# Hybrid attention decoder step on one core: when the dilated stage loads the next pair, turns its bounds and stores its output, and where two small steps sit in the sample stage

**Trace summary.** One profiled execution on the slowest core, in us unless ns is written; L12 is line 12 of the kernel. 1 busy time (PEld: TensorE's weight loads), 2 busy tenths in 40 slices (PEclk: granted clock), 3 DMA queues, 4 the chain that ended last, 5 costly groups with the idle time before them and its releaser, 6 DMA issues. The chain is left out here.

```text
span 3723.8 us, 50233 instructions
## 1 busy us (share of the span) xinstructions
PE 3505.0 (94%) x18196; PEld 2735.5 (73%) x18240; DVE 1486.1 (40%) x2873; ACT 980.2 (26%) x1424; POOL 1103.9 (30%) x1030
## 2 busy tenths in 40 slices
PE   7999999799997998899988899999998899999999
PEld 7987788455555776654436788888886788888888
DVE  2223333465536665243323344334333334433333
ACT  3323222255551222222223212211113311111111
POOL 1224366477774655512331100010001100000000
PEclk9999999899998998799998999999999999999999
DMA  5546767866655766389864111111114111111111
GB/s 196 191 160 211 238 196 224 207 164 195 191 171 140 202 184 174 122 346 337 304 209 136 57 46 51 56 51 45 45 56 139 53 46 46 45 43 36 40 39 62
DMA packets 303528, 507.60 MB, mean 136 GB/s; under 512 B 48850, under 2 KB 190676, under 8 KB 297940
## 3 DMA queue, kind: packets, MB, share of 16 engines
q1 hardware_dynamic: 266356, 370.29, 33.4%
q10 hardware_dynamic: 23032, 80.04, 6.4%
q0 software_dynamic: 13952, 54.80, 4.1%
HBM read 408.18 MB, written 164.50 MB: 154 GB/s over the span
## 5 line engine op out<-in xcount | busy, mean ns | idle before, releaser
L2919 DVE TENSOR_TENSOR fin_x<-mlp_y,fin_x 128x512 f32<-128x512 f32 x544 | 350.0, 685 | 750.1 <-PE mlp_y L2962 750.1
L2879 POOL TENSOR_TENSOR mlp_u<-fox_in_squares 128x1024 f32<-128x1024 f32 (+2 forms) x80 | 131.7, 1646 | 1334.7 <-ACT fox_in_squares L2820 1334.7
L2939 PE MATMUL mlp_u<-fin_h_hi,fin_w_hi 128*128 128x512 f32 (+2 forms) x1280 | 450.9, 352 | 14.0 <-PEq L55 14.0
L2940 PE MATMUL mlp_u<-fin_h_lo,fin_w_hi 128*128 128x512 f32 (+2 forms) x1280 | 450.8, 352 | 0.0
L2941 PE MATMUL mlp_u<-fin_h_hi,fin_w_lo 128*128 128x512 f32 (+2 forms) x1280 | 450.6, 352 | 0.0
L2962 PE MATMUL mlp_y<-fin_w_hi,mlp_u_lo 128*128 128x512 f32 x1088 | 425.1, 391 | 0.0
L674 PE MATMUL proj_z<-proj_w_lo,proj_x_hi 128*128 128x512 f32 (+1 forms) x816 | 303.5, 372 | 0.0
L673 PE MATMUL proj_z<-proj_w_hi,proj_x_hi 128*128 128x512 f32 (+1 forms) x748 | 281.4, 376 | 10.7 <-DVE proj_w_lo L518 10.7
L675 PE MATMUL proj_z<-proj_w_hi,proj_x_lo 128*128 128x512 f32 (+1 forms) x748 | 276.2, 369 | 0.0
L2939 PEld LDWEIGHTS mlp_u<-fin_h_hi,fin_w_hi 128*128 128x128 f32 x1280 | 241.3, 189 | 37.3 <-issue 14.5
L2940 PEld LDWEIGHTS mlp_u<-fin_h_lo,fin_w_hi 128*128 128x128 f32 x1280 | 241.3, 189 | 22.2
(11 more groups left out here) (290 smaller groups left out, 6778.3 us busy)
## 6 DMA issues: line engine op xcount, KB each, us to landing
samp_v_in<-in_cache_v POOLq DMA_DIRECT2D x128, 256.0 KB, 4.9
fin_w_raw<-in_w_up SPq DMA_DIRECT2D x64, 512.0 KB, 3.8
fin_w_raw<-in_w_down SPq DMA_DIRECT2D x64, 512.0 KB, 4.1
out_new_win_k<-in_win_k ACTq DMA_DIRECT2D x8, 4080.0 KB
out_new_win_v<-in_win_v ACTq DMA_DIRECT2D x8, 4080.0 KB
samp_k_in<-in_cache_k SPq DMA_DIRECT2D x80, 256.0 KB, 5.0
proj_x_hi<-scratch_xt SPq DMA_DIRECT2D x34, 512.0 KB, 4.8
proj_x_lo<-scratch_xt SPq DMA_DIRECT2D x34, 512.0 KB, 5.8
```

Of the source, the lines that this page charges most:

```text
L2919: dve.tensor_tensor(part, y_ps[(tiles * par + t) % 2][0:rows, q * D_G:(q + 1) * D_G], part, ALU.add).then_inc(y_added, 1)
L2939: pe.matmul(out, hi, h_hi[:, k, c0:c0 + n], start=(k == 0), stop=False)
L2940: pe.matmul(out, hi, h_lo[:, k, c0:c0 + n], start=False, stop=False)
```

**Starting point.**

| | before |
|---|---|
| time, median of 3 runs | 3733.39 us |
| the profiled execution, time / span | 3725.42 / 3723.8 us |
| TensorE busy, whole span | 3505.0 us (94%) |
| mean granted TensorE clock | 0.971 |
| TensorE busy, 1200 to 1300 us | 95.08 of 100 us |
| TensorE busy, 1400 to 1500 us | 88.10 of 100 us |
| VectorE busy, 1125 to 1200 us | 53.24 of 75 us |
| DMA share, 1570 to 1650 us | 0.95 |
| store of `o_sb`, issue to landing, min / median / max | 2.3 / 6.8 / 16.3 us |

**Task.**

```python
DILATED_PAIRS = ((128, 1), (512, 4), (2048, 16))

def _dilated_prompt(q, k, v):           # q, k, v: (1, 2048, 8 heads, 64)
    ...
    for (w, d) in DILATED_PAIRS:
        ...
        s = jnp.einsum('brnqhd,brnkhd->brnhqk', qr, kcat, preferred_element_type=jnp.float32) * scale
        s = jnp.where(valid[None, None, :, None], s, NEG_INF)
        m = s.max(-1)
        p = jnp.exp(s - m[..., None])
        l = p.sum(-1)
        o = jnp.einsum('brnhqk,brnkhd->brnqhd', p, vcat.astype(jnp.float32))
        ...
    return _combine(outs, lses)         # weights: softmax over the branches' log sums

def _fox_sample(q, k, v, logf, ck, cv, clogf, page_table):
    ...
    lf = clogf[page_table].astype(jnp.float32).reshape(db, n_pages * PAGE_SIZE, N_HEADS_A)
    r = lax.cumsum(lf, axis=1, reverse=True) - lf
    ...                                 # r is added to the scores against the cached keys
```

**Modification.** In the dilated stage the K and Q loads of the next pair are issued for all four macros before the loop that waits for V buffers, instead of inside it. Three turns move one step earlier: for the first pair macros 2 and 3 go from steps 4 and 8 to 3 and 7, for the others macro 3 from step 7 to 6. The output buffer `o_sb` has two slots instead of four. In the sample stage the two small groups of transposes move from slots 6 and 8 to 3 and 5, and what hangs on them moves along.

```diff
--- before.py
+++ after.py
@@ -1346,10 +1346,10 @@
             continue
         if pair + ahead == 0:
             counts = [16] + [8] * 7
-            first, done, turns = 0, LOW_BASE[1], [None, 0, 4, 8]
+            first, done, turns = 0, LOW_BASE[1], [None, 0, 3, 7]
         else:
             counts = [80 * (k + 1) // 18 - 80 * k // 18 for k in range(18)]
-            first, done, turns = -11, 0, [FAR_END - NS_DIL, FAR_END - NS_DIL + 1, 1, 7]
+            first, done, turns = -11, 0, [FAR_END - NS_DIL, FAR_END - NS_DIL + 1, 1, 6]
         for k, count in enumerate(counts):
             s = first + k + NS_DIL * ahead
             if 0 <= s < NS_DIL:
@@ -1393,7 +1393,6 @@
     PT_N = 8
     TAIL = 5
     OUT_STEP = FAR_END + 1
-    O_SLOTS = 4
 
     with Phase(nc, "dil") as ph:
         ka = [dil_in["ka"], ph.sb("ka", [P, 2, SEQ], F32R)]
@@ -1409,7 +1408,7 @@
         nm = ph.sb("nm", [P, 2, MACROS, MACRO, 2])
         den = ph.sb("den", [HD + 1, 2, Q_COLS])
         rden = ph.sb("rden", [P, 2, MACRO, 2])
-        o_sb = ph.sb("o_sb", [P, O_SLOTS, MACRO, P])
+        o_sb = ph.sb("o_sb", [P, 2, MACRO, P])
         ident_bf = ph.sb("ident_bf", [P, P], BF16)
         mask_bf = ph.sb("mask_bf", [P, 2, Q_COLS], BF16)
         low_ps = [ph.ps(f"low{j}", [P, Q_COLS]) for j in range(LOW_BANKS)]
@@ -1442,7 +1441,7 @@
         inverted = ph.sem("inverted")
         o_turned = ph.sem("o_turned")
         posted = ph.sem("posted")
-        o_sent = ph.sems("o_sent", O_SLOTS)
+        o_sent = ph.sems("o_sent")
         moved = ph.sem("moved")
         block = ph.block()
         SET_UP = 9
@@ -1533,13 +1532,12 @@
             for p in range(1, HEAD_PAIRS):
                 if p >= 2:
                     sp.wait_ge(scored, 2 * NS_DIL * (p - 1))
+                for x in range(MACROS):
+                    load_a(p, x)
                 for x in range(MACROS - 1):
                     for kind in range(2):
                         products_done(p - 1, last_use[kind, x])
                         load_v(p, kind, x)
-                        if kind == 0:
-                            load_a(p, x)
-                load_a(p, MACROS - 1)
                 sp.wait_ge(scored, 2 * (NS_DIL * (p - 1) + FAR_END))
                 for x in range(MACROS - 1):
                     load_b(p, x)
@@ -1624,7 +1622,7 @@
                 act.wait_ge(posted, n + 1)
                 p, m = divmod(n, MACROS)
                 act.dma_start(dram["att"][m * Q_COLS:(m + 1) * Q_COLS, D_G + p * P:D_G + (p + 1) * P]
-                              .rearrange("(j p) d -> p j d", p=P), o_sb[:, n % O_SLOTS, :, :]).then_inc(o_sent[n % O_SLOTS], 16)
+                              .rearrange("(j p) d -> p j d", p=P), o_sb[:, n % 2, :, :]).then_inc(o_sent[n % 2], 16)
 
             act.dma_start(dram["new_win_v"][:, PAST - DEC_SEQ:PAST, :],
                           dram["v_b"][SEQ:SEQ + N_SAMPLE, :].rearrange("(b q) d -> b q d", q=DEC_SEQ))\
@@ -1652,8 +1650,8 @@
                 for n in macro_out(G, 3):
                     send(n)
             act.wait_ge(moved, 16 * (HEADS + 1))
-            for k in range(O_SLOTS):
-                act.wait_ge(o_sent[k], 16 * HEAD_PAIRS * MACROS // O_SLOTS)
+            for k in range(2):
+                act.wait_ge(o_sent[k], 16 * HEAD_PAIRS * MACROS // 2)
 
         @block.vector
         def _(dve):
@@ -1705,9 +1703,9 @@
             def post(n):
                 dve.wait_ge(inverted, n + 1)
                 dve.wait_ge(o_turned, n + 1)
-                if n >= O_SLOTS:
-                    dve.wait_ge(o_sent[n % O_SLOTS], 16 * (n // O_SLOTS))
-                dve.tensor_tensor(o_sb[:, n % O_SLOTS, :, :].rearrange("p j (z d) -> p j z d", z=2),
+                if n >= 2:
+                    dve.wait_ge(o_sent[n % 2], 16 * (n // 2))
+                dve.tensor_tensor(o_sb[:, n % 2, :, :].rearrange("p j (z d) -> p j z d", z=2),
                                   x_ps[:, :].rearrange("p (j z d) -> p j z d", j=MACRO, z=2),
                                   rden[:, n % 2, :, :].unsqueeze(3).to_broadcast([P, MACRO, 2, HD]), ALU.mult)\
                     .then_inc(posted, 1)
@@ -1886,7 +1884,7 @@
 GROUP_BASE = [sum(len(x) for x in GROUPS[:n]) for n in range(len(STAGES) + 1)]
 N_GROUPS = GROUP_BASE[-1]
 SLOTS = N_GROUPS + 1 + len(GROUPS[-1])
-LF_SLOT, R_SLOT = 6, 8
+LF_SLOT, R_SLOT = 3, 5
 
 
 def group_at(G):
```

**Forecast.** TensorE was taken to bound the dilated stage (busy 95 of 100 us where nothing is late). The terms -18 (late Q and clock), +5 (turns) and +9 (output slots) gave -4 us, about 3729; predicted 3728 us, range 3708 to 3745.

**After the run.** Slower: a run takes 0.95% more time than it did.

The changed kernel takes 3763.60 us (median of four runs, 3760.31 to 3769.47) beside 3731.07 us for the kernel before on the same chip: the ratio is 1.0095, 95% interval 1.0076 to 1.0113. It is slower by about 33 us as the difference of the medians (35 us by the ratio), where -4 us were forecast. The profiled execution has a span of 3765.4 us and a mean granted clock of 0.967.

A forecast was written before the change was run, and what follows sets the result against it.

The forecast's parts named there:

- Late Q: Dilated stage: TensorE waits 11.7 us for the next pair's Q; early K and Q loads remove this, with clock about -18 us.
- 6 us of low clock: Dilated stage: after the longest Q wait TensorE works at 0.50 of full clock for some 12 us; full clock saves about 6.
- Turns right behind their last score: Dilated stage: five more turns wait for VectorE's maxima, about +6 us, less perhaps 1 us of vanishing `qb` waits.
- Output slots: Dilated stage: with two slots each pair's third `post` waits about 3 us for the first store; +9 us in all.
- Sample slots: Sample stage: shifted steps keep their place in the slots' rhythm; put at 0, with 3 us either way.
- The strongest way to slower: Dilated stage: stores land near 16.3 us, each pair stalls 8 us or more, clock falls; about 3752 us. Slower: chance 0.14.

**Why the prediction was wrong.**

**The main cause.** The kernel got slower above all because two output slots, instead of four, make VectorE wait for the stores of the dilated stage: 27.7 us in four waits. TensorE stands still for some 20 us of that and then works for a while at a lower clock (0.50 from 1510 to 1515 us). With the four slots put back and the rest of the change kept, the kernel took 3735.2 us, 1.0034 times the kernel before instead of 1.0095. So the slots account for about 23 us (14 to 31) of the 35 us that the ratio of the whole change stands for. The second cause is in the sample stage, where the first of the two small groups of transposes now comes before its data: TensorE waits 12.7 us there. With both groups put back into slots 6 and 8 the ratio was 1.0070, 9 us less (0 to 19), and that stage was 21 us shorter in the traces.

**Late Q, right in kind, too large.** The forecast said that the early loads remove 11.7 us of waiting and 6 us of low clock, -18 us. The waits vanished. Alone, the early loads gave a ratio of 0.9972, -11 us (-14 to -7). The waits are enough to account for that, and the 6 us of clock can't be found in the traces: from 1260 to 1550 us the granted clock was 0.91 before and 0.92 with the early loads.

**Turns right behind their last score, right.** The forecast was +5 us net. The waits for the maxima went from 2.4 to 11.1 us, and the turns alone made the kernel 4 us slower (1.0010, interval 1.0000 to 1.0021).

**Output slots, the term of the sum that was furthest off for sure.** The forecast saw the mechanism: the first store must land within 3.8 us or VectorE stalls, and TensorE behind it. It put +9 us on this, and measured were +23 us. The share of the stalls that TensorE sees was about right: 9 of 12 us forecast, 20 of 27.7 us measured (its waits for low-score banks rose by 14.4 us, those in the tail by 5.8). What was wrong is the stalls themselves, 3 us each forecast, 5.1 to 8.2 us measured, because one landing time stood for all: the median of sixteen stores, 6.8 us. The stores did not land near it.

In the third pair and in the tail the long landing was there in the kernel before. The forecast looked only at the third `post` of a pair, which wants the first store. In the third pair it is the fourth `post` that waited, for the second store, issued 2.7 us behind a 4080 KB copy on the same queue; that store took 14.1 us in the kernel before and 13.4 us now. The first store of the tail took 8.5 us before and 8.4 us now. No run took the copy away, so that it is the copy which holds the store up is likely but not shown. With two slots and nothing else changed these two waits were 16.8 us, and the kernel was 19 us slower (10 to 27), so that most of the 23 us needs no other part of the change.

In the first two pairs the stores landed in 2.3 us before, and with two slots alone nobody waited for them. The same change issues sixteen 256 KB loads for the next pair just before and beside these stores, and with them they took 8.0 to 11.3 us. With the early loads alone the first two took 12.1 and 12.7 us, which shows that it is the loads that slow them. That two parts of one change meet in the queues was not in the sum at all. It made two more waits, 12.4 us on VectorE; in time it added 4 us (23 against 19), which the intervals do not tell from nothing. The Trainium skill says in "DMA: Bandwidth & Descriptors", section "Issuing engines are not separate DMA queues", that transfers started by different engines run on the same 16 DMA engines and interleave. This trace agrees: the loads were issued by the sync engine and the stores by ScalarE, and the first store took 10.2 us instead of 2.3.

What the stalls cost in clock stays open. Windows behind the longest show it fall: from 1505 to 1510 us TensorE did nothing, and the next 5 us ran at 0.50. Over whole runs, six of each kernel, the mean granted clock was 0.966 with two slots and 0.969 with four. But 23 us of time against 20 us of TensorE's waits leaves no sure room for a large price.

**Sample slots, missed.** The forecast put them at zero, with 3 us either way, since they keep their place in the rhythm. What it left out is what slot 3 needs: the loads of the cached and the new log-forget values (512 KB and 2 KB) are the last two of nine in ScalarE's queue. Before, they were issued at 1580.6 and 1581.1 us and used at 1635.3. Now they were issued at 1601.1 and 1601.6 and wanted at 1621.2, and TensorE went on at 1633.9, after 12.7 us of waiting, 32 us after the issue, with the DMA engines full (1.00 to 1.05) all the time and its clock down at 0.50 from 1625 us on. The price is 9 us by putting the slots back (0 to 19) and 16 to 21 us by the length of that stage in the traces, so this term may have been as far off as the other. With these two loads put first the wait vanished, and a mask of 4 KB, now third behind them, landed in 9.2 us instead of 1.6 us. VectorE waited 6.9 us for it and TensorE 4.0 us, and the whole kernel was no faster (1.0092). The Trainium skill says in "DMA: Bandwidth & Descriptors", section "Queues, rings and completion order", that a queue's descriptors on a DMA engine are consumed in ring order. The two orders of loads agree with that: the mask was early when it stood first and late when it stood behind 512 KB.

**The strongest way to slower was near the mark.** It named stores that land late and the clock behind them, at 3752 us, with a chance of 0.14 for slower. It asked for stores near their slowest of 16.3 us in every pair and stalls of 8 us or more; landings of 8 to 13 us and stalls of 5.1 to 8.2 us were enough. Its time left out the sample slots. The change's own loads, and the 14.1 us landing in the kernel before, should have raised that chance.

**What stays open.** The parts do not add up exactly. Singly the ratios give -11 (loads) +4 (turns) +19 (two slots), and putting the sample slots back gives 9, together 21 us beside 35 measured. The meeting of loads and stores can explain only some 4 of the missing 14 us. The other 10 or so are missing without it: with four slots the kernel was 13 us slower than before, where loads, turns and sample slots make 2. If the sample slots cost nearer to 20 us, as the traces allow, the parts come to about 32 us, and little of the gap is left. The intervals of single parts are 7 to 19 us wide, and neither a kernel with loads and turns alone together nor one with the sample slots alone was run.

**What to carry to other kernels.**

A buffer's slots are paid for by the time from the issue of its store to the landing, in the queues as the change leaves them. Take the landing time of the very transfer that will be waited for, for every use of the buffer and not for the first one alone, and ask which other transfers stand in front of it and which ones the same edit moves there. When work moves earlier, list every load that it needs, with its issue time and its place in the queue: here the last two of nine loads had no 20 us to spare. Where a new stall of TensorE lasts some us, look at the clock of the windows behind it as well. And compare the clocks of two traces before a difference between them is put down to the change.

**What the runs showed of the hardware.**

A store of 256 KB that lands 2.3 us after its issue in quiet queues (DMA share 0.31 from 1255 to 1275 us in the kernel before) took 8.0 to 12.7 us when a burst of loads from another engine's queue was under way (share 1.04 from 1270 to 1290 us with the early loads alone), and 13.4 to 14.1 us when issued 2.7 us behind a 4080 KB copy on its own queue. A 4 KB load landed in 1.6 us as the first of nine in its queue and in 9.2 us as the third, behind one of 512 KB. The last two of the nine, 512 KB and 2 KB, were there 32 us after their issue, while the DMA engines moved 404 to 420 GB/s.
